# Sixteen adaLN panels spread over the 27 panels of block 1's projection, with three transfer buffers in turn

### What is the reference?

```python
mod = jax.nn.silu(c) @ w_ada[i] + b_ada[i]            # (1,1024) @ (1024,6144)
shift_m, scale_m, gate_m, shift_f, scale_f, gate_f = jnp.split(mod, 6, axis=-1)
h = modulate(rms_norm(x, g_pre_mix[i]), shift_m, scale_m)
p = h @ w_in[i]                                       # (256,1024) @ (1024,6912)
...
x = x + gate_m[:, None, :] * rms_norm(merged @ w_out[i], g_post_mix[i])
h = modulate(rms_norm(x, g_pre_ffn[i]), shift_f, scale_f)
```

### What was edited?

All sixteen adaLN panels go through three buffers in turn (panel j into buffer j mod 3), each with its own semaphore. `ADA_AFTER` lists the splits after which VectorE works one off: `[0, 1, 3, 5, 6, 8, 10, 11, 13, 15, 16, 18, 20, 21, 23, 25]`. SyncE refills a buffer ahead of the load of projection panel i when i - 4 is in that list. The 27 panels are written out on SyncE, VectorE and TensorE instead of partly in loops. No arithmetic is changed.

```diff
-ADA_RING_EARLY = 2
+ADA_LATER = 24 - ADA_FIRST
+ADA_AFTER = [i * (IN1 - 2) // (ADA_LATER - 1) for i in range(ADA_LATER)]
...
+def ada_slot(k, j):
+    return k.ada_first[:, ADA_FIRST + j % ADA_MORE, :]
...
 def load_with_ada(k, sp, d):
-    def ada(n, slot, used, landed=k.ada_landed):
-        sp.wait_ge(k.ada_products, products_before(used + 1))
-        sp.dma_start(slot, flat(d["w_ada"], n)).then_inc(landed, 16)
...
-    def one(i, p, _):
-        if p.par == 0:
-            ada(p.half + (ADA_PRELOADED - 2), k.ada_slot, p.half + (ADA_PRELOADED - 3))
-        panel(i + 8, p)
-    for i in range(2, 8):
-        if i == 4:
-            ada(ADA_PRELOADED, k.ada_slot, ADA_FIRST, k.ada_early_landed[0])
-        if i == 6:
-            ada(ADA_PRELOADED + 1, k.ada_first[:, ADA_FIRST + 1, :], ADA_FIRST + 1, k.ada_early_landed[1])
-        panel(i, Panel.of(i))
-    section(sp, 8, IN1 - 8, one)
-    ada(ADA_PRELOADED + ADA_LAST - 1, k.ada_slot, ADA_PRELOADED + ADA_LAST - 2)
+    for i in range(2, IN1):
+        if i - 4 in ADA_AFTER:
+            j = ADA_AFTER.index(i - 4)
+            if j + ADA_MORE < ADA_LATER:
+                sp.wait_ge(k.ada_products, products_before(ADA_FIRST + j + 1))
+                sp.dma_start(ada_slot(k, j), flat(d["w_ada"], ADA_FIRST + j + ADA_MORE)).then_inc(
+                    k.ada_landed[j % ADA_MORE], 16)
+        p = Panel.of(i)
+        sp.wait_ge(k.lo_ready, p.count(1))
+        load(k, sp, p.par, p.half, flat(d["w_in"], i), IN_K)
...
+def dve_split_with_ada(k, dve):
+
+    for i in range(IN1):
+        ahead(split_lo, k, dve, Panel.of(i), "same" if i < IN1 - 2 else None, IN_K)
+        if i in ADA_AFTER:
+            j = ADA_AFTER.index(i)
+            n = ADA_FIRST + j
             dve.drain()
-            dve.wait_ge(k.ada_landed, p.half * 16 - 16)
-            dve_ada(k, dve, 1, k.ada_slot, p.half + ADA_PRELOADED)
-    section(dve, start + IN1_PEELED, count - IN1_PEELED, one, 0, nxt)
+            if j < ADA_MORE:
+                dve.wait_ge(k.ada_first_landed[n], 16)
+            else:
+                dve.wait_ge(k.ada_landed[j % ADA_MORE], (j // ADA_MORE) * 16)
+            dve_ada(k, dve, j % 2, ada_slot(k, j), max(n - 1, ADA_FIRST))
+
+
+def pe_project_with_ada(k, pe):
+
+    pe_project(k, pe, 0, 1, 2, W1, ready=(k.hl_ready, 0))
+    done = 0
+    for i in range(1, IN1):
+        pe_project(k, pe, i, 1, 2, W1)
+        while done < ADA_LATER and ADA_AFTER[done] + 2 <= i:
+            pe_ada(k, pe, ADA_FIRST + done, done % 2, products_before(ADA_FIRST + done + 1))
+            done += 1
+    for j in range(done, ADA_LATER):
+        pe_ada(k, pe, ADA_FIRST + j, j % 2, products_before(ADA_FIRST + j + 1))
```

More of the change, by code:

```diff
@@ L60 @@
 IN1, AB, OUT, GU, DOWN = 27, 8, 4, 22, 8
-assert ADA_LAST == IN1 // 2
-IN1_PEELED = ADA_MORE + ADA_RING_EARLY
+ADA_LATER = 24 - ADA_FIRST
+ADA_AFTER = [i * (IN1 - 2) // (ADA_LATER - 1) for i in range(ADA_LATER)]
+assert len(set(ADA_AFTER)) == ADA_LATER
 SINGLES, IN2 = 3, 19
@@ L364, in semaphores @@
     k.ada_first_landed = [sem(f"ada_first_landed{i}") for i in range(ADA_PRELOADED)]
-    k.ada_landed = sem("ada_landed")
+    k.ada_landed = [sem(f"ada_landed{i}") for i in range(ADA_MORE)]
     k.ada_products = sem("ada_products")
@@ L373, in semaphores @@
     k.meta_loaded = sem("meta_loaded")
-    k.ada_early_landed = [sem(f"ada_early_landed{i}") for i in range(ADA_RING_EARLY)]
     k.vec_loaded = sem("vec_loaded")
@@ L534, in products_before @@
     return n - len(ADA_TENSOR)
+def ada_slot(k, j):
+    return k.ada_first[:, ADA_FIRST + j % ADA_MORE, :]
 def load_with_ada(k, sp, d):
-    def ada(n, slot, used, landed=k.ada_landed):
-        sp.wait_ge(k.ada_products, products_before(used + 1))
-        sp.dma_start(slot, flat(d["w_ada"], n)).then_inc(landed, 16)
-    def panel(i, p):
+    for i in range(2, IN1):
[6 more added lines that the diff above has]
+        p = Panel.of(i)
         sp.wait_ge(k.lo_ready, p.count(1))
         load(k, sp, p.par, p.half, flat(d["w_in"], i), IN_K)
-    def one(i, p, _):
-        if p.par == 0:
-            ada(p.half + (ADA_PRELOADED - 2), k.ada_slot, p.half + (ADA_PRELOADED - 3))
-        panel(i + 8, p)
-    for i in range(2, 8):
-        if i == 4:
-            ada(ADA_PRELOADED, k.ada_slot, ADA_FIRST, k.ada_early_landed[0])
-        if i == 6:
-            ada(ADA_PRELOADED + 1, k.ada_first[:, ADA_FIRST + 1, :], ADA_FIRST + 1, k.ada_early_landed[1])
-        panel(i, Panel.of(i))
-    section(sp, 8, IN1 - 8, one)
-    ada(ADA_PRELOADED + ADA_LAST - 1, k.ada_slot, ADA_PRELOADED + ADA_LAST - 2)
 def flat(ap, i):
@@ L636, in tile_mm, with pe_project @@
     return mm(out, k.w_lo[:, par, c], hi, start=False, stop=stop)
-def pe_project(k, pe, start, count, tiles, W, loop=0, ada=False, ready=None):
+def pe_project(k, pe, start, count, tiles, W, loop=0, ready=None):
     n = W.stop - W.start
@@ L651, in one @@
         last.then_inc(k.panel_done, 1)
-        if ada and p.par == 1:
-            ada_n = p.half + (ADA_PRELOADED - 1)
-            pe_ada(k, pe, ada_n, 1, products_before(ada_n + 1))
     peeled = 0
@@ L714, in dve_mod @@
     dve.drain()
[L717 to L732, removed]
-            dve.drain()
-            dve.wait_ge(k.ada_landed, p.half * 16 - 16)
-            dve_ada(k, dve, 1, k.ada_slot, p.half + ADA_PRELOADED)
-    section(dve, start + IN1_PEELED, count - IN1_PEELED, one, 0, nxt)
+def dve_split_with_ada(k, dve):
[4 more added lines that the diff above has]
+            n = ADA_FIRST + j
+            dve.drain()
+            if j < ADA_MORE:
[13 more added lines that the diff above has]
+        pe_ada(k, pe, ADA_FIRST + j, j % 2, products_before(ADA_FIRST + j + 1))
 def pe_down(k, pe, start, W, first, loop=0):
@@ L2151, in program_tensor @@
         pe_ada(k, pe, 2 * i, i % 2, i + 1)
[L2152 to L2159, removed]
+    pe_project_with_ada(k, pe)
     stage_end(k, pe, 1)
@@ L2283, in program_vector @@
     split_lo(k, dve, Panel.of(1), IN_K)
-    dve_split_with_ada(k, dve, 0, IN1, (None, None))
+    dve_split_with_ada(k, dve)
     dve.wait_ge(k.ada_done, ADA_PRELOADED + ADA_LAST + 2)
```

### What did one profiled run look like?

One profiled execution on the slowest core, in us unless ns is written; L12 is line 12 of the kernel. 1 busy time (PEld: TensorE's weight loads), 2 busy tenths in 40 slices (PEclk: granted clock), 3 DMA queues, 4 the chain that ended last, 5 costly groups with the idle time before them and its releaser, 6 DMA issues.

```text
span 2414.7 us, 38635 instructions
## 1 busy us (share of the span) xinstructions
PE 2094.7 (87%) x14904; PEld 1983.4 (82%) x14904; DVE 1372.6 (57%) x2062; ACT 968.7 (40%) x1405; POOL 82.8 (3%) x106
## 2 busy tenths in 40 slices
PE   8798558896899989989979679997998997778997
PEld 7798538894799979988966579997998895567997
DVE  6877455544766565645442575555564555356654
ACT  3233343332455345433543245434543354234542
POOL 1421010000000000000000000000000000000000
PEclk7899767876899989999965699998999996579999
DMA  7565000000445524534410134552453441023552
GB/s 301 209 244 191 7 17 1 0 0 26 151 157 191 193 105 174 183 122 150 167 49 1 37 140 159 181 183 99 173 190 122 144 174 48 1 102 108 190 201 96
DMA packets 43368, 300.98 MB, mean 125 GB/s; under 512 B 4688, under 2 KB 6880, under 8 KB 11024
## 3 DMA queue, kind: packets, MB, share of 16 engines
q1 hardware_dynamic: 42688, 296.90, 33.8%
q0 software_dynamic: 592, 2.87, 0.4%
HBM read 298.70 MB, written 1.05 MB: 124 GB/s over the span
## 4 chain that ended last, share of the span: by engine, by line
PE 77%; DVE 12%; DVEq 4%; ACT 3%; issue 2%; DMA 2%; POOL 0%; POOLq 0%; ACTq 0%; SPq 0%
PE acc L634 20%; PE acc L636 19%; PE acc L635 19%; PE acc L1893 2%; DVE w_lo L616 2%; PE mb L1864 1%; ACT w_hi L609 1%; DVE rstd L794 1%; PE mb L1441 1%; PE mb L706 1%; PE acc L1441 1%; DVEq L1003 1%; PE mb L853 1%; DVE f L897 1%; PE mb L1865 1%
## 5 line engine op out<-in xcount | busy, mean ns | idle before, releaser
L634 PE MATMUL acc<-h_hi,w_hi 128*128 128x272 f32 (+1 forms) x3040 | 884.3, 291 | 57.5 <-DVE h_lo L843 29.1
L636 PE MATMUL acc<-h_hi,w_lo 128*128 128x272 f32 (+1 forms) x3040 | 879.8, 289 | 0.0
L635 PE MATMUL acc<-h_lo,w_hi 128*128 128x272 f32 (+1 forms) x3040 | 878.5, 289 | 0.0
L616 DVE TENSOR_TENSOR w_lo<-land,w_hi 128x2048 fp32r<-128x2048 f32 (+2 forms) x257 | 589.4, 2294 | 256.4 <-ACT w_hi L609 255.9
L634 PEld LDWEIGHTS acc<-h_hi,w_hi 128*128 128x128 f32 x3040 | 585.7, 193 | 63.4 <-issue 48.5
L609 ACT ACTIVATE w_hi<-land 128x2048 fp32r<-128x2048 f32 (+2 forms) x257 | 490.7, 1910 | 321.9 <-PE acc L636 245.8
L636 PEld LDWEIGHTS acc<-h_hi,w_lo 128*128 128x128 f32 x3040 | 586.2, 193 | 0.0
L635 PEld LDWEIGHTS acc<-h_lo,w_hi 128*128 128x128 f32 x3040 | 585.3, 193 | 0.1
L634 PE MATMUL acc<-a_hi,w_hi 128*128 128x272 f32 (+1 forms) x880 | 251.1, 285 | 0.8 <-DVE w_lo L616 0.7
L636 PE MATMUL acc<-a_hi,w_lo 128*128 128x272 f32 (+1 forms) x880 | 250.5, 285 | 0.0
L635 PE MATMUL acc<-a_lo,w_hi 128*128 128x272 f32 (+1 forms) x880 | 250.0, 284 | 0.0
(11 more groups left out here) (476 smaller groups left out, 2573.4 us busy)
## 6 DMA issues: line engine op xcount, KB each, us to landing
land<-in_w_gu SPq DMA_DIRECT2D x110, 1024.0 KB, 4.8
land<-in_w_in SPq DMA_DIRECT2D x65, 1024.0 KB, 4.8
land<-in_w_down SPq DMA_DIRECT2D x40, 1408.0 KB, 6.0
ada_first<-in_w_ada SPq DMA_DIRECT2D x24, 1024.0 KB, 6.0
land<-in_w_ab SPq DMA_DIRECT2D x24, 512.0 KB, 3.3
land<-in_w_out SPq DMA_DIRECT2D x12, 1024.0 KB, 4.8
land<-in_w_in_single SPq DMA_DIRECT2D x6, 512.0 KB, 3.2
const<-in_const POOLq DMA_DIRECT2D x1, 1134.0 KB, 5.7
```

Source lines behind the costliest of these rows:

```text
L616: k.nc.vector.tensor_tensor(k.w_lo[:, p.par, 0:size * P], k.land[:, p.par, 0:size * P], k.w_hi[:, p.par, 0:size * P].bitcast(F32), ALU.sub ...
L634: mm(out, k.w_hi[:, par, c], hi, start=start, stop=False)
L635: mm(out, k.w_hi[:, par, c], lo, start=False, stop=False)
L636: return mm(out, k.w_lo[:, par, c], hi, start=False, stop=stop)
```

### How long did it take before?

| what | value |
|---|---|
| time, median of 3 runs | 2418.52 us (2417.45 to 2421.46) |
| the profiled execution's own time | 2416.53 us |
| its span in the profile | 2414.7 us |
| PE, DVE, ACT, POOL busy, share of the span | 87%, 57%, 40%, 3% |
| `w_lo` split (L616), mean of one | 2.29 us |
| `w_hi` split (L609), mean of one | 1.91 us |
| one 1 MB panel of `w_in`, issue to landing, median | 4.8 us |
| one 1 MB panel of `w_ada`, issue to landing, median | 6.0 us |
| start of the fourth projection panel (panel 3) on PE | 66.54 us |
| PE busy in 80 to 90 us, 100 to 110 us, 110 to 120 us | 5.53, 7.41, 7.90 us of 10 |
| PE busy in each ten us from 150 to 220 us, matmuls | 10.00 us, 87 |
| PE busy in 220 to 230 us, in 230 to 240 us | 9.55, 3.29 us of 10 |

### What did the forecast say?

Late panel loads were to pace the projection: 164 us from split 3 (66.5 us) to split 24, then three panels of 5.6 us, ending near 247 instead of 229 us; 18 us more, less a few, gave 2433 us, range 2415 to 2446.

### Faster or slower?

Slower: a run takes 1.5% more time than it did.

The changed kernel took 2454.28 us (median of 6 runs, 2446.17 to 2461.24) against 2417.78 us for the kernel before (6 runs): a ratio of 1.0153, 95% interval 1.0131 to 1.0174, or 36.5 us slower. The forecast was 2433 us, with a range of 2415 to 2446: the direction came out, and the time lies above the range. The profiled execution spans 2451.1 us, 36.4 us more than before. Nearly all of it lies in block 1's projection: the first matmul of the attention stage starts at 269.48 us, before at 230.68 us. From there on the two traces run nearly alike; the 2.4 us that are missing again at the end are less than the scatter of that part, which took 2171.8 to 2186.6 us in the six profiled executions of this document.

The account below looks back on a forecast made before the run.

Parts of the forecast that it names:

- nine links: Projection, splits 3 to 24: nine late loads, each 16.0 us from split i - 2 to split i, where PE needs 11.2.
- The sum on VectorE: The adaLN sum after split i - 2, which the refill and panel load wait for: 4.4 us with its gap.
- The landing: In the projection, refill and panel land 7.4 us after the refill's issue, measured once.
- The three panels behind split 24: End of the projection on PE: three panels of 5.6 us each after the row of late loads.
- the forecast sum of +18 us: The projection ends near 247 instead of 229 us, 18 us more.
- the discount: A few us taken off the 18 us, since the one landing measured may be a long one.
- The other side: Projection panels land early enough to hide the late loads, and 15.2 us of early waits go: 2404 us; faster 0.13.
- early waits of 15.2 us: Early in the projection, PE waits 10.2 us for splits and 5.0 us for adaLN sums.

### Why the direction was right and the size too small

**The main cause.** SyncE issues transfers in order. The change put the refill of an adaLN buffer ahead of the load of projection panel i. The refill waits for the weighted sum of an adaLN panel, which VectorE forms only after split i - 2 (the split of a projection panel is its parting into `w_hi` on ScalarE and `w_lo` on VectorE), and the load needs no more than split i - 2. So that load came a whole sum late and behind another megabyte. Nine such loads in a row set the pace of the projection, and the attention stage behind it started at 269.5 instead of 230.7 us. With the refill moved behind by one panel, where the sum is done anyway, and everything else as changed, the kernel took 2411.4 us instead of 2454.3. With the panel issued ahead of the refill and the wait kept it took 2423.7. So the megabyte in front accounts for 30.6 of these 42.9 us when it is taken away first, and the wait for the other 12.3. The shares are rough, since the 2454.3 us come from other runs: by the ratios to the kernel before they are 27 and 13 us, and by the start of the attention stage in one execution of each (269.5, 242.8 and 224.6 us) 26.7 and 18.2 us.

**Right: the mechanism and its count.** The prediction named this wait. It counted nine links, each from one split to the next but one by way of a sum and a late load, in a row between splits 3 and 24. The chain of waits after the change holds exactly nine transfers of projection panels there.

**Wrong: two terms of the sum.** The prediction put 164 us between the ends of split 3 and split 24; the trace shows 185.2 (65.02 to 250.18). Two terms make up the difference of 21:

- The sum on VectorE was put at 4.4 us, read late in the projection, where GpSimd is idle. Three of the sums on the row of links fall where GpSimd works on the token shift, its elementwise work on the projected tiles, and end 8.8 us after the end of their split, 13.1 us more in all. One of them, from its split to its last addition, in the changed kernel:

```profile
101.12 2.29 DVE L609 TENSOR_TENSOR w_lo<-land,w_hi 128x2048 fp32r<-128x2048 f32 x1 [8.56 <-ACT w_hi L602]
110.94 1.24 DVE L679 TENSOR_TENSOR sq_post<-sq_post 128x256 f32<-128x256 f32 x1
```

With the token shift left out all sums took 4.3 us, the slowest of a group of 40 multiplications in them 355 ns instead of 886, and the kernel 2436.2 us. The trace before already showed the two speeds, in the last large addition of an early and of a late sum:

```profile
61.51 1.46 DVE L687 TENSOR_TENSOR sq_post<-sq_post,upd 128x512 f32<-128x512 f32 x1
171.38 0.69 DVE L687 TENSOR_TENSOR sq_post<-sq_post,upd 128x512 f32<-128x512 f32 x1
```

- The landing was put at 7.0 us from the panel's issue, from a single instance. The nine took 71.6 us to the start of ScalarE's work, 8.0 each: 8.5 us more. Why one lands in 7 and another in 8 us stays open. In the changed kernel those with the next panel's load within 2.2 us behind them landed in 8.1 to 8.4 us, four of the other five in 6.9 to 7.6. But with the sums at their old places under the new order, loads followed just as closely landed in 6.8 to 7.1 us, all but one.

Together these are 21.6 us; the other sums were 0.1 us shorter than assumed. Split 3 ended 1.5 us earlier than put (65.0 and not 66.5). The three panels behind split 24, put at 5.6 us each from a count of matmul records (87 in ten us), took 6.0 with the small matmuls of the sums, 1.2 us more; before, too, two panels took 11.9 us and not 11.2. With these terms the forecast sum of +18 us becomes +38 to +39, where the attention stage did start 38.8 us later.

**Wrong: the discount.** From +18 us some three were taken off because the one landing measured might be a long one. It was shorter than any of the nine. A doubt about one term was used in one direction only, while the doubt about the sum's length pointed the other way.

**The other side.** That panels would land early enough and the early waits of 15.2 us go, for 2404 us (2403.3 by the sum), did not happen. But even with the late loads put right, the kernel gains only 0.13% (interval 0.02 to 0.23%) on the kernel before. The early waits of TensorE for splits fell from 10.2 to 8.1 us and for sums from 5.0 to 2.4. Spreading the sums did not take them out of the stretch where GpSimd slows VectorE: six ran slowly in either kernel, by some 20 us in all before and some 19 us with the late loads put right. The even list itself is neither the cause of the loss nor much of a gain; the old list with the new order of transfers took 2452.4 us.

### What carries over to other kernels?

In a queue that is worked off in order, a wait belongs to every transfer behind it: before a refill is put ahead of a load, ask which of the two conditions comes true later, and place the refill behind a wait that already covers it. Here one panel of distance was worth 40 to 43 us, and the order of two issues 27 to 31 us. The Trainium skill's page "DMA: Bandwidth & Descriptors" advises, under "Rules for kernel authors", to issue a transfer early and wait for it late. This case agrees (2411.4 us with the loads issued early, 2454.3 with them late), and shows that an early issue can be lost to another transfer's wait in the same queue. And take the duration of an operation from the stretch in which it will run: the same sum cost 4.4 or 8.8 us, by what a neighbouring engine did at that time.

### What did the runs show of the hardware?

VectorE's multiplications of 128x256 floats with a scalar, about 350 ns as a rule, took up to 1127 ns in the changed kernel (886 in the group of forty into `sq_post`, 1127 in that into `upd`); none was above 355 ns in the run without the token shift on GpSimd. GpSimd is slowed in turn. In the changed kernel its first subtraction of a pair of tiles, which overlaps split 5 on VectorE (79.30 to 81.59 us, not slowed), is long, and the same operation behind it is short:

```profile
80.12 2.37 POOL L1199 TENSOR_TENSOR c<-p_in 128x512 f32 x1 [2.94 <-ACTq L971]
...
85.95 1.28 POOL L1199 TENSOR_TENSOR c<-p_in 128x512 f32 x1 [0.69 <-issue]
```

It ends at 82.49 us, 0.9 us after the split. If it ran only then, an operation of GpSimd takes about 0.9 us by itself. The sum that follows on VectorE holds five more of them whole and 0.7 us of this first one: 4.5 to 5.2 us together, as an estimate. That sum was 4.4 us longer than without GpSimd's work. The Trainium skill's page "SBUF — State Buffer" (section "SBUF: two separate sides") describes a pair of ports that VectorE and GpSimd share as an exclusive lock: whichever starts first holds it for its whole instruction, and the other waits. On VectorE's side this page of the Trainium skill names operations in a two-port mode, or with two inputs in SBUF while GpSimd reads SBUF. These rows fit such a lock, in both directions: the split was not slowed while GpSimd's subtraction was long, and the sum was slowed by about GpSimd's own time. No run here shows in which mode the multiplications ran, and none tells the lock from another way of taking turns.
